# Layer 0's differential queries and keys as seven block products in place of eight

## The chip, the cores and the metric

One Trainium2 chip, one core (a NeuronCore with TensorE, VectorE, ScalarE, GpSimd and SyncE, which issues the loads). The metric is the device time of one execution in microseconds; a kernel's time is the median of its runs.

## The reference

The program is a two-layer transformer block followed by a second block with a recurrent mixer and 16 experts; everything is in float32. Only the input projection of layer 0 is touched. 256 latent tokens and 256 context tokens of width 1024, normed and modulated, are multiplied by one weight matrix of 2304 columns:

```python
p = hx @ w_in            # 256 x 1024 by 1024 x 2304; the same for hc
qa, qb = ab_queries(p_q)             # 512 + 512 columns
ka, va, kb, vb = ab_keys_values(p_kv)  # 128, 128, 512, 512 columns
qa, ka = apply_axial_rope(qa, tab), apply_axial_rope(ka, tab)
qb, kb = rope_diff(qb, tab), rope_diff(kb, tab)
```

`qb` and `kb` are the differential queries and keys: attention over them takes the difference of two softmaxes. Rotary positions are applied to the latent tokens' queries and keys alone. The change touches how `qb` and `kb` are computed for both halves of the tokens.

## The kernel before

Activations lie transposed: a tile `H` of 128 partitions x 8 chunks of the width x 512 tokens (`HALF[0]`, the first 256 columns, are the latent tokens, `HALF[1]` the context). Weights come through `ring`, six slots of 2 MB, loaded by SyncE in the order of the list `jobs`. Each job's `after` is the job whose slot it takes, and SyncE waits until TensorE has counted that job in `weights_used` before it issues the load (lines 2440 to 2448). `used()` puts that count on the first matmul behind the job's work that doesn't close a group.

`pe_ab_in` (line 1184) works through five weight jobs, `("ab_in", 0)` to `("ab_in", 4)`: 512 columns of plain queries, 512 of differential queries, 256 of plain keys and values, 512 of differential keys, 512 of differential values. Behind each of the first four come two jobs of the modulation table (`pe_ada_job`). For each of 13 chunks of 128 columns, `pe_dense` issues eight matmuls of 128 x 128 weights on all 512 tokens into one PSUM bank. `act_ab_in` (ScalarE) copies the bank to `QK[:, cq, :]`. `rotate(cq)` is one matmul on the latent half, by the permutation `perm_ab`, which for a chunk is issued behind the next chunk's matmuls; `dve_rope` (VectorE, lines 1242 to 1244) makes three operations of 256 columns of it. Chunk 4 (the plain keys) is spread by VectorE into `QK` 4 and 5 with four copies (line 1253), and both are rotated behind the value columns of the same job. VectorE takes the chunks strictly in the order of `ROPED`: 0 to 3, 6 to 9, 4, 5, 10 to 13.

PSUM has eight banks. `take` hands out seven of them in turn, whatever the use, and TensorE waits there until the bank's last reader has freed it (`bank_free`). Each engine runs its own list of instructions in order.

The feed-forward part of layer 0 (class `Pairs`, line 920) already computes a product of two blocks of columns by two halves of the tokens with seven block products of four matmuls of 256 columns each: `dve_four` (lines 977 to 980) makes four sums of the activations, `dve_blocks` (lines 987 to 990) four sums of weight blocks for each pair, and VectorE adds the products up (lines 1016 to 1030).

Of the kernel before, what the change touches and what calls it, by code (L numbers as in the profile page):

```python
# [149 lines left out]
def build(nc, A, tab_f, tab_m, vrows, out):  # L150
    es = ExitStack()
    with es:
# [101 lines left out]
        four_ready = Signal(sem("four_ready"))  # L254
        blocks_ready = Signal(sem("blocks_ready"))
        silu_ready = Signal(sem("silu_ready"))
        pair_hid = Signal(sem("pair_hid"))


# [47 lines left out]

        AB_COLS = [(0, 512), (512, 1024), (1024, 1280), (1280, 1792), (1792, 2304)]
        ada_jobs(0, range(4))
        for i, (a, b) in enumerate(AB_COLS):  # L310
            job(("ab_in", i), rows(A["ab_w_in"][0], 0, D, a, b))
            if i < 4:
                ada_jobs(0, range(4 + 2 * i, 6 + 2 * i))
        ada_jobs(1)
        ada_jobs(2)
        for i in range(2):
# [864 lines left out]
        ROPED = [c for _, _, c in AB_CHUNKS[:9]] + [5] + [c for _, _, c in AB_CHUNKS[9:]]  # L1181
        rope_base = roped.plan(len(ROPED))

        def pe_ab_in(pe, pre):
            pe.wait_ge(tables_loaded, 16)
            turn = []

            def rotate(cq):
                b = take(pe, ("rot", cq))
                freed(pe, ("qk", cq))  # L1190
                mm(ps[:, b, 0:TX], ft("perm_ab"), QK[:, cq, 0:TX], True, True, b)

            for jb in range(5):
                n = AB_COLS[jb][1] - AB_COLS[jb][0]
                w = weights(pe, ("ab_in", jb))[:, 0:KD * n].rearrange("p (k n) -> p k n", k=KD)
                for jj, col, cq in AB_CHUNKS:
                    if jj == jb:
                        pe_dense(pe, ("qk", cq), w, col * P, H, T2, pre=pre if cq == 0 else None)
                        turn.append(cq)
                        if len(turn) > 1:  # L1200
                            rotate(turn.pop(0))
                        if cq == 4:
                            place[("qk", 5)] = place[("qk", 4)]
                            turn.append(5)
                if jb in (2, 4):
                    for t in range(4):
                        b = take(pe, ("v", jb, t))
                        width, c0 = (P, P) if jb == 2 else (512, 0)
                        for k in range(KD):
                            mm(ps[:, b, 0:width], H[:, k, t * P:(t + 1) * P], w[:, k, c0:c0 + width], k == 0,  # L1210
                               k == KD - 1, b if k == KD - 1 else None)
                if jb in (2, 3):
                    while turn:
                        rotate(turn.pop(0))
                used()
                if jb == 2:
                    pe_ada_turn(pe, 0, 1)
                if jb < 4:
                    for n in range(4 + 2 * jb, 6 + 2 * jb):
                        pe_ada_job(pe, 0, n)  # L1220
            pe_ada_turn(pe, 0, 2)

        def act_ab_in(c):
            for jb in range(5):
                for jj, col, cq in AB_CHUNKS:
                    if jj == jb and cq != 4:
                        b = full_of(c.eng, ("qk", cq))
                        c.free(S.activation(QK[:, cq, :], ps[:, b, :], ACT.Copy), ("qk", cq))
                if jb in (2, 4):
# [16 lines left out]
        def dve_ab_in(c):  # L1246
            c.eng.wait_ge(tables_loaded, 16)
            for i, cq in enumerate(ROPED):
                if cq == 4:
                    b = full_of(c.eng, ("qk", 4))  # L1250
                    for g in range(2):
# [1256 lines left out]
        def _(dve):  # L2508
# [4 lines left out]
            dve_small(c)  # L2513
            dve_adaln0(c)
            pre0a.dve(c)
            dve_lam(c)
            dve_ab_in(c)
            attn0.dve(c)
# [44 lines left out]
```

## Time and profile before

| | |
|---|---|
| median of 3 runs | 2498.96 us (2498.46 to 2502.54) |
| the profiled execution's own time | 2497.85 us |
| its span | 2496.1 us |
| TensorE busy | 2038.2 us (82%) |
| VectorE busy | 760.5 us (30%) |
| ScalarE busy | 445.4 us (18%) |
| granted clock of TensorE, mean | 0.913 of full |
| data moved | 614.98 MB, mean 246 GB/s |

The span is what the engines' records cover; the execution's own time is 1.75 us longer. Busy shares are means over stages that differ: the input projection of layer 0 lies between 41.9 and 190 us of the span, attention behind it until about 340 us, and from about 1600 us on the experts' weights come in at about 428 GB/s.

### The profile page before, as it was taken

To read this page: it belongs to the slowest core of one execution; us is meant where nothing else is said; L and a number is where in the kernel's file an instruction comes from. 1 tells how busy PE (TensorE), PEld (TensorE's weight loads), DVE (VectorE), ACT (ScalarE), POOL (GpSimd) and SP (SyncE) were. 2 spreads that over 40 slices of the span, in tenths; PEclk is the share of its full clock that TensorE was granted. 3 is DMA by queue.
4 is the path that set the end of the run, shared out by engine and by line. 5 is a ranking of instruction groups with operands and counts; after the bars stand their busy time and mean duration, and the time that the engine had idled before them with its cause. 6 is when DMAs were issued, how large, how long until landed. Compare 5 with 4: busy or idle time off the path is not lost.

```text
span 2496.1 us, 28771 instructions
## 1 busy us (share of the span) xinstructions
PE 2038.2 (82%) x11807; PEld 1281.0 (51%) x11807; DVE 760.5 (30%) x1671; ACT 445.4 (18%) x963; POOL 12.6 (1%) x23
## 2 busy tenths in 40 slices
PE   6998899999999999999999999665655555556565
PEld 3544368888747857899877777222211111111111
DVE  3217745555401556685037522200000000000001
ACT  3004534010101446311033221000000000000000
POOL 0000000000000000000000000000000000000000
PEclk9999999999999999999999989878888788777778
DMA  9557861331321531354522326799999999999997
GB/s 382 203 202 283 323 237 34 102 101 47 86 79 42 151 118 35 130 153 117 203 99 93 135 77 236 302 427 428 427 428 427 428 428 428 428 427 428 427 428 324
DMA packets 181171, 614.98 MB, mean 246 GB/s; under 512 B 26192, under 2 KB 121680, under 8 KB 147248
## 3 DMA queue, kind: packets, MB, share of 16 engines
q1 hardware_dynamic: 180224, 610.38, 62.4%
q0 software_dynamic: 816, 2.76, 0.4%
q8 instruction: 94, 1.54, 0.2%
q14 instruction: 37, 0.30, 0.0%
HBM read 612.06 MB, written 1.05 MB: 246 GB/s over the span
## 4 chain that ended last, share of the span: by engine, by line
PE 59%; DMA 34%; DVE 4%; ACT 2%; issue 1%; SPq 0%; POOL 0%; DVEq 0%; ACTq 0%
PE ps L388 57%; DMA ring<-in_expert_w_up 13%; DMA ring<-in_expert_w_gate 11%; DMA ring<-in_expert_w_down 8%; DMA ring<-in_ab_w_in 1%; PE ps L809 1%; DVE ST L844 1%; DVE X L756 0%; DVE AR L755 0%; ACT AR L862 0%; ACT AR L874 0%; DVE H L707 0%; DVE AR L896 0%; DVE ps L843 0%; PE ps L538 0%
## 5 line engine op out<-in xcount | busy, mean ns | idle before, releaser
L388 PE MATMUL ps<-ring,AR 128*32 128x256 f32 (+2 forms) x4336 | 567.7, 622 | 354.7 <-DMA ring<-in_expert_w_up 129.7
L388 PEld LDWEIGHTS ps<-ring,AR 128*32 128x32 f32 (+1 forms) x4336 | 192.8, 134 | 705.4 <-issue 238.2
L388 PE MATMUL ps<-H,ring 128*128 128x256 f32 (+2 forms) x2240 | 512.4, 387 | 7.9 <-ACT H L693 5.1
L388 PEld LDWEIGHTS ps<-H,ring 128*128 128x128 f32 x2240 | 403.0, 191 | 103.7 <-issue 55.0
L388 PE MATMUL ps<-AR,ring 128*128 128x256 f32 (+2 forms) x1548 | 359.7, 390 | 3.9 <-DVE AR L999 2.9
L388 PEld LDWEIGHTS ps<-AR,ring 128*128 128x128 f32 x1548 | 273.5, 191 | 84.4 <-issue 53.1
L2294 DVE TENSOR_TENSOR AR<-AR,ps 128x512 f32<-128x512 f32 x16 | 11.0, 688 | 583.0 <-PE ps L388 583.0
L388 PE MATMUL ps<-AR 128*128 128x128 f32 (+7 forms) x1200 | 172.6, 336 | 19.1 <-ACT AR L862 8.6
L388 PEld LDWEIGHTS ps<-AR 128*128 128x128 f32 (+4 forms) x1200 | 127.2, 181 | 50.7 <-issue 44.5
L2280 ACT ACTIVATE AR<-ps 128x512 f32<-128x512 f32 x16 | 9.6, 597 | 522.7 <-PE ps L388 522.7
L2311 DVE TENSOR_TENSOR AR<-ps,X 32x256 f32<-32x256 f32 x60 | 25.2, 420 | 253.7 <-PE ps L388 252.1
L388 PE MATMUL ps<-ring,H 128*128 128x512 f32 (+1 forms) x224 | 76.6, 502 | 0.0
L388 PE MATMUL ps<-ring,SC 128*32 128x512 f32 x576 | 69.6, 609 | 2.5 <-DMA ring<-in_ada_w 2.5
L750 DVE TENSOR_TENSOR H<-H 128x256 f32<-128x256 f32 x21 | 8.9, 425 | 200.9 <-ACT H L736 200.9
L388 PE MATMUL ps<-ring 128*128 128x256 f32 x288 | 68.0, 379 | 0.0
L844 DVE TENSOR_REDUCE ST<-ps 128x1 f32<-128x512 f32 (+1 forms) x96 | 57.8, 602 | 25.2 <-PE ps L388 23.1
L862 ACT ACTIVATE AR<-ps,ST 128x512 f32<-128x512 f32 (+1 forms) x96 | 59.1, 616 | 24.2 <-DVE ST L851 21.1
L388 PEld LDWEIGHTS ps<-ring 128*128 128x128 f32 x288 | 54.7, 190 | 7.4
L2286 ACT ACTIVATE AR<-ps 128x512 f32<-128x512 f32 x16 | 9.6, 597 | 268.9 <-PE ps L2249 268.8
L388 PEld LDWEIGHTS ps<-ring,H 128*128 128x128 f32 x224 | 37.5, 191 | 37.8 <-issue 37.7
L388 PE MATMUL ps<-H,AR 128*128 128x128 f32 (+2 forms) x312 | 56.2, 331 | 0.0
L809 PEld LDWEIGHTS ps<-FTAB,AR 128*128 128x128 f32 x272 | 30.0, 142 | 43.6 <-issue 39.6
(297 smaller groups left out, 1447.1 us busy)
## 6 DMA issues: line engine op xcount, KB each, us to landing
ring<-in_expert_w_gate SPq DMA_DIRECT2D x64, 2048.0 KB, 23.3
ring<-in_expert_w_down SPq DMA_DIRECT2D x63, 2048.0 KB, 23.2
ring<-in_expert_w_up SPq DMA_DIRECT2D x61, 2048.0 KB, 23.3
ring<-in_ada_w SPq DMA_DIRECT2D x36, 2048.0 KB, 10.4
ring<-in_ffn_w SPq DMA_DIRECT2D x44, 1024.0 KB, 7.6
ring<-in_w_in SPq DMA_DIRECT2D x12, 2048.0 KB, 7.8
ring<-in_ffn_w SPq DMA_DIRECT2D x16, 1408.0 KB, 7.0
ring<-in_ab_w_in SPq DMA_DIRECT2D x4, 2048.0 KB, 16.0
```

What stands on the lines that cost most here:

```text
L388: m = nc.tensor.matmul(out_, lhsT=lhsT, rhs=rhs, start=start, stop=stop)
L750: ins = V.tensor_tensor(self.SQ(0)[:, self.t], self.SQ(0)[:, self.t], self.SQ(k)[:, self.t], ALU.add)
L809: m = nc.tensor.transpose(ps[:, b, j * P:(j + 1) * P], PR[:, i % 2, u, j * P:(j + 1) * P], ident)
L844: c.step(V.reduce_max(st[:, m:m + 1], ps[:, b, 0:g.nk], axis=AX_X))
L862: c.free(S.activation(PR[:, i % 2, m, 0:g.nk], ps[:, b, 0:g.nk], ACT.Exp, bias=st[:, 2 + m:3 + m], scale=g.scale, accum_out=st[:, 6 + m:7 ...
L2280: c.free(S.activation(GT, ps[:, b, :], ACT.Silu), ("hg", e))
L2286: c.free(S.activation(HT.rearrange("p a b -> p (a b)"), ps[:, b, :], ACT.Copy), ("ht", e))
L2294: c.free(V.tensor_tensor(HS, GT, ps[:, b, :], ALU.mult), ("hu", e))
L2311: ins = V.tensor_tensor(YE[32 * q:32 * q + 32, g, t * TX:(t + 1) * TX], ps[32 * t:32 * t + 32, b, 0:TX], GFR[32 * t:32 * t + 32, t, :], AL ...
```

## The change

The 512 columns of `("ab_in", 1)` and of `("ab_in", 3)` are no longer computed in chunks but in four pairs of chunks (`AB_PAIRS`), chunks 6 and 7, 8 and 9, 10 and 11, 12 and 13. A pair's eight block products (two column blocks x two halves of the width x two halves of the tokens) become seven, each four matmuls of 128 x 128 weights on 256 columns (`pe_ab_pair`). VectorE makes four sums of the activations once (`dve_ab_four`, into the ring slot `ab_held`), four sums of weight blocks for each pair (`dve_ab_blocks`), and seven additions for each pair (`dve_ab_pair`). ScalarE copies only a pair's first product. The slot `ab_held` takes no load between job 1 and job 19, so five slots serve jobs 7 to 18.

```diff
--- before.py
+++ after.py
@@ -254,6 +254,7 @@
         four_ready = Signal(sem("four_ready"))
         blocks_ready = Signal(sem("blocks_ready"))
         silu_ready = Signal(sem("silu_ready"))
+        ab_four, ab_blocks = sem("ab_four"), sem("ab_blocks")
         pair_hid = Signal(sem("pair_hid"))
 
 
@@ -307,10 +308,13 @@
 
         AB_COLS = [(0, 512), (512, 1024), (1024, 1280), (1280, 1792), (1792, 2304)]
         ada_jobs(0, range(4))
+        ab_held = slot_of[job_at["ada", 0, 1]]
+        last_in[ab_held] = job_at["ada", 0, 3] + 10.5
         for i, (a, b) in enumerate(AB_COLS):
             job(("ab_in", i), rows(A["ab_w_in"][0], 0, D, a, b))
             if i < 4:
                 ada_jobs(0, range(4 + 2 * i, 6 + 2 * i))
+        assert job_at["ab_in", 3] == job_at["ada", 0, 3] + 10
         ada_jobs(1)
         ada_jobs(2)
         for i in range(2):
@@ -1181,20 +1185,97 @@
         ROPED = [c for _, _, c in AB_CHUNKS[:9]] + [5] + [c for _, _, c in AB_CHUNKS[9:]]
         rope_base = roped.plan(len(ROPED))
 
+        AB_PAIRS = [(jb, j, cq) for jb, cq0 in ((1, 6), (3, 10)) for j, cq in ((0, cq0), (2, cq0 + 2))]
+        AB_SUMS = [[ar(11264 + 1536 * q + 512 * a, 4, P) for a in range(3)] for q in range(2)]
+        AB_FOUR = [ring[:, ab_held, 1024 * a:1024 * (a + 1)].rearrange("p (k t) -> p k t", k=4) for a in range(4)]
+        AB_X, AB_Y = HALF
+
+        AB_AT = (4, 4, 10, 10)
+
+        def ab_block(p, m, a):
+
+            jb, j, _ = AB_PAIRS[p]
+            w = ring[:, slot_of[job_at["ab_in", jb]], :].rearrange("p (k n) -> p k n", k=KD)
+            return w[:, 4 * a:4 * a + 4, (j + m) * P:(j + m + 1) * P]
+
+        def qk_done(cq):
+
+            for p, (_, _, first) in enumerate(AB_PAIRS):
+                if cq in (first, first + 1):
+                    return ("ab", 2 if cq == first else 4, p)
+            return ("qk", cq)
+
+        def pe_ab_pair(pe, p):
+            T1, T2, T3, T4 = AB_FOUR
+            S1, S2, S4 = AB_SUMS[p % 2]
+            A11, A12, S3, A22 = (ab_block(p, m, a) for m in range(2) for a in range(2))
+            B11, B21, B22 = H[:, 0:4, AB_X], H[:, 4:8, AB_X], H[:, 4:8, AB_Y]
+            for n, A_, B_ in ((1, A11, B11), (2, A12, B21), (6, S2, T2), (7, S3, T3), (5, S1, T1), (4, A22, T4), (3, S4, B22)):
+                b = take(pe, ("ab", n, p))
+                if n == 6:
+                    pe.wait_ge(ab_four, 1)
+                    pe.wait_ge(ab_blocks, p + 1)
+                for k in range(4):
+                    mm(ps[:, b, 0:TX], A_[:, k, :], B_[:, k, :], k == 0, k == 3, b if k == 3 else None)
+
+        def dve_ab_four(c, pre):
+            T1, T2, T3, T4 = AB_FOUR
+            (B11, B12), (B21, B22) = ((H[:, a:a + 4, AB_X], H[:, a:a + 4, AB_Y]) for a in (0, 4))
+            c.eng.wait_ge(weights_used, job_at["ada", 0, 1] + 1)
+            c.eng.wait_ge(h_ready.sem, pre.h + 2 * KD)
+            c.step(V.tensor_tensor(T1, B12, B11, ALU.subtract))
+            c.step(V.tensor_tensor(T2, B22, T1, ALU.subtract))
+            c.step(V.tensor_tensor(T3, B22, B12, ALU.subtract))
+            c.mark(V.tensor_tensor(T4, B21, T2, ALU.subtract), ab_four, 1)
+
+        def dve_ab_blocks(c, p):
+            S1, S2, S4 = AB_SUMS[p % 2]
+            A11, A12, A21, A22 = (ab_block(p, m, a) for m in range(2) for a in range(2))
+            n = job_at["ab_in", AB_PAIRS[p][0]]
+            c.eng.wait_ge(slot_loaded[slot_of[n]], loaded_at[n])
+            c.step(V.tensor_tensor(S1, A21, A22, ALU.add))
+            c.step(V.tensor_tensor(A21, A11, A21, ALU.subtract))
+            c.step(V.tensor_tensor(S2, S1, A11, ALU.subtract))
+            c.mark(V.tensor_tensor(S4, A12, S2, ALU.subtract), ab_blocks, p + 1)
+
+        def dve_ab_pair(c, p):
+
+            cq = AB_PAIRS[p][2]
+            v, u, w, y = QK[:, cq, AB_X], QK[:, cq, AB_Y], QK[:, cq + 1, AB_X], QK[:, cq + 1, AB_Y]
+
+            def product(n):
+                return ps[:, full_of(c.eng, ("ab", n, p)), 0:TX]
+
+            freed(c.eng, ("ab", 1, p))
+            c.free(V.tensor_tensor(u, v, product(6), ALU.add), ("ab", 6, p))
+            c.free(V.tensor_tensor(v, v, product(2), ALU.add), ("ab", 2, p))
+            c.free(V.tensor_tensor(w, u, product(7), ALU.add), ("ab", 7, p))
+            p5 = product(5)
+            c.step(V.tensor_tensor(y, w, p5, ALU.add))
+            c.free(V.tensor_tensor(u, u, p5, ALU.add), ("ab", 5, p))
+            c.free(V.tensor_tensor(w, w, product(4), ALU.add), ("ab", 4, p))
+            c.free(V.tensor_tensor(u, u, product(3), ALU.add), ("ab", 3, p))
+
         def pe_ab_in(pe, pre):
             pe.wait_ge(tables_loaded, 16)
             turn = []
 
             def rotate(cq):
                 b = take(pe, ("rot", cq))
-                freed(pe, ("qk", cq))
+                freed(pe, qk_done(cq))
                 mm(ps[:, b, 0:TX], ft("perm_ab"), QK[:, cq, 0:TX], True, True, b)
 
             for jb in range(5):
                 n = AB_COLS[jb][1] - AB_COLS[jb][0]
                 w = weights(pe, ("ab_in", jb))[:, 0:KD * n].rearrange("p (k n) -> p k n", k=KD)
+                for p, (jj, _, cq) in enumerate(AB_PAIRS):
+                    if jj == jb:
+                        pe_ab_pair(pe, p)
+                        while turn:
+                            rotate(turn.pop(0))
+                        turn += [cq, cq + 1]
                 for jj, col, cq in AB_CHUNKS:
-                    if jj == jb:
+                    if jj == jb and jb not in (1, 3):
                         pe_dense(pe, ("qk", cq), w, col * P, H, T2, pre=pre if cq == 0 else None)
                         turn.append(cq)
                         if len(turn) > 1:
@@ -1222,8 +1303,13 @@
 
         def act_ab_in(c):
             for jb in range(5):
+                for p, (jj, _, cq) in enumerate(AB_PAIRS):
+                    if jj == jb:
+                        b = full_of(c.eng, ("ab", 1, p))
+                        S.activation(QK[:, cq, AB_X], ps[:, b, 0:TX], ACT.Copy).then_inc(bank_free[b], 1)
+                        freed(c.eng, ("ab", 1, p))
                 for jj, col, cq in AB_CHUNKS:
-                    if jj == jb and cq != 4:
+                    if jj == jb and cq != 4 and jb not in (1, 3):
                         b = full_of(c.eng, ("qk", cq))
                         c.free(S.activation(QK[:, cq, :], ps[:, b, :], ACT.Copy), ("qk", cq))
                 if jb in (2, 4):
@@ -1246,6 +1332,13 @@
         def dve_ab_in(c):
             c.eng.wait_ge(tables_loaded, 16)
             for i, cq in enumerate(ROPED):
+                if i in (1, 8):
+                    dve_ab_blocks(c, i // 4)
+                for p in range(len(AB_PAIRS)):
+                    if i == AB_AT[p]:
+                        if p % 2 == 0:
+                            dve_ab_blocks(c, p + 1)
+                        dve_ab_pair(c, p)
                 if cq == 4:
                     b = full_of(c.eng, ("qk", 4))
                     for g in range(2):
@@ -2513,6 +2606,7 @@
             dve_small(c)
             dve_adaln0(c)
             pre0a.dve(c)
+            dve_ab_four(c, pre0a)
             dve_lam(c)
             dve_ab_in(c)
             attn0.dve(c)
```

What stands in each engine's list, with the waits of each row. First TensorE at the two pairs of `("ab_in", 1)`. Before, the last two chunks and the rotations between them (`H` by `ring` is a chunk, `AR` by `FTAB` a rotation):

```order
L388 MATMUL ps<-AR,FTAB 128x256 [waits bank_free6,bank_free2]
L388 MATMUL ps<-H,ring 128x512 [waits bank_free3]
L388 MATMUL ps<-H,ring 128x512 x7
L388 MATMUL ps<-AR,FTAB 128x256 [waits bank_free1,bank_free4]
L388 MATMUL ps<-H,ring 128x512 [waits bank_free5]
L388 MATMUL ps<-H,ring 128x512 x7
L388 MATMUL ps<-AR,FTAB 128x256 [waits bank_free3,bank_free6]
L388 MATMUL ps<-ring,SC 32x512 [waits slot_loaded2]
L388 MATMUL ps<-ring,SC 32x512 x7
```

After, the end of the first pair, rotation 3, and the start of the second pair:

```order
L392 MATMUL ps<-ring 128x256 [waits bank_free4]
L392 MATMUL ps<-ring 128x256 x3
L392 MATMUL ps<-H,AR 128x256 [waits bank_free5]
L392 MATMUL ps<-H,AR 128x256 x3
L392 MATMUL ps<-AR,FTAB 128x256 [waits bank_free4,bank_free6]
L392 MATMUL ps<-H,ring 128x256 [waits bank_free0]
L392 MATMUL ps<-H,ring 128x256 x3
L392 MATMUL ps<-H,ring 128x256 [waits bank_free1]
L392 MATMUL ps<-H,ring 128x256 x3
L392 MATMUL ps<-ring,AR 128x256 [waits ab_blocks,ab_four,bank_free2]
L392 MATMUL ps<-ring,AR 128x256 x3
```

Rotation 3 moved from behind chunk 6 to behind the whole first pair, and the second pair's first matmul waits for bank 0, which the first pair's second product took.

Second, VectorE at the same place. Before, ropes of chunks 3, 6 and 7 (rope: three rows):

```order
L1242 TENSOR_TENSOR AR<-ps,FTAB 128x256 [waits bank_full0,roped]
L1243 TENSOR_TENSOR AR<-AR,FTAB 128x256 [waits bank_free0]
L1244 TENSOR_TENSOR AR<-AR 128x256 [waits dve_step]
L1242 TENSOR_TENSOR AR<-ps,FTAB 128x256 [waits bank_full2,roped]
L1243 TENSOR_TENSOR AR<-AR,FTAB 128x256 [waits bank_free2]
L1244 TENSOR_TENSOR AR<-AR 128x256 [waits dve_step]
L1242 TENSOR_TENSOR AR<-ps,FTAB 128x256 [waits bank_full4,roped]
L1243 TENSOR_TENSOR AR<-AR,FTAB 128x256 [waits bank_free4]
L1244 TENSOR_TENSOR AR<-AR 128x256 [waits dve_step]
```

After, the rope of chunk 3 (its first row waits for bank 6, rotation 3's), the sums of blocks for the second pair, and the first additions of the first pair; the row that waits for `bank_full0` is the one that frees bank 0:

```order
L1328 TENSOR_TENSOR AR<-ps,FTAB 128x256 [waits bank_full6,roped]
L1329 TENSOR_TENSOR AR<-AR,FTAB 128x256 [waits bank_free6]
L1330 TENSOR_TENSOR AR<-AR 128x256 [waits dve_step]
L1236 TENSOR_TENSOR AR<-ring 128x512 [waits slot_loaded2,roped]
L1237 TENSOR_TENSOR ring<-ring 128x4x128 [waits dve_step]
L1238 TENSOR_TENSOR AR<-AR,ring 128x512 [waits dve_step]
L1239 TENSOR_TENSOR AR<-ring,AR 128x512 [waits dve_step]
L1250 TENSOR_TENSOR AR<-AR,ps 128x256 [waits bank_full1,bank_free6,ab_blocks]
L1251 TENSOR_TENSOR AR<-AR,ps 128x256 [waits bank_full0,bank_free1]
```

The sums and additions now stand between the rope of chunk 3 and that of chunk 6.

Third, VectorE at chunk 4. Before, the rope of chunk 9, the copies of chunk 4 and the rope of 4:

```order
L1242 TENSOR_TENSOR AR<-ps,FTAB 128x256 [waits bank_full1,bank_free7]
L1243 TENSOR_TENSOR AR<-AR,FTAB 128x256 [waits bank_free1]
L1244 TENSOR_TENSOR AR<-AR 128x256 [waits dve_step]
L1253 COPY AR<-ps 64x512 [waits bank_full0,roped]
L1253 COPY AR<-ps 64x512 [waits dve_step] x3
L1242 TENSOR_TENSOR AR<-ps,FTAB 128x256 [waits bank_full6,bank_free0]
L1243 TENSOR_TENSOR AR<-AR,FTAB 128x256 [waits bank_free6]
L1244 TENSOR_TENSOR AR<-AR 128x256 [waits dve_step]
```

After (bank 1 is rotation 9's, bank 2 chunk 4's; slot 3 is that of `("ab_in", 3)`):

```order
L1328 TENSOR_TENSOR AR<-ps,FTAB 128x256 [waits bank_full1,bank_free7]
L1329 TENSOR_TENSOR AR<-AR,FTAB 128x256 [waits bank_free1]
L1330 TENSOR_TENSOR AR<-AR 128x256 [waits dve_step]
L1236 TENSOR_TENSOR AR<-ring 128x512 [waits slot_loaded3,roped]
L1237 TENSOR_TENSOR ring<-ring 128x4x128 [waits dve_step]
L1238 TENSOR_TENSOR AR<-AR,ring 128x512 [waits dve_step]
L1239 TENSOR_TENSOR AR<-ring,AR 128x512 [waits dve_step]
L1346 COPY AR<-ps 64x512 [waits bank_full2,ab_blocks]
L1346 COPY AR<-ps 64x512 [waits dve_step] x3
L1328 TENSOR_TENSOR AR<-ps,FTAB 128x256 [waits bank_full2,bank_free2]
```

And TensorE at that place after the change, from chunk 4's matmuls on:

```order
L392 MATMUL ps<-H,ring 128x512 [waits bank_free2,slot_loaded5]
L392 MATMUL ps<-H,ring 128x512 x7
L392 MATMUL ps<-AR,FTAB 128x256 [waits bank_free1,bank_free3]
L392 MATMUL ps<-ring,H 128x128 [waits bank_free4]
L392 MATMUL ps<-ring,H 128x128 [waits bank_free5]
L392 MATMUL ps<-ring,H 128x128 [waits bank_free6]
L392 MATMUL ps<-ring,H 128x128 [waits bank_free0]
L392 MATMUL ps<-AR,FTAB 128x256 [waits bank_free5,bank_free1]
L392 MATMUL ps<-AR,FTAB 128x256 [waits bank_free2]
L392 MATMUL ps<-AR,FTAB 128x256 [waits bank_free2,bank_free3]
```

Rotation 9 moved from behind chunk 4's matmuls to behind the value columns, and ahead of the copies VectorE now has four sums, whose weights must have landed. Rotations 4 and 5 wait for the copies (bank 2).

## Rows read from the trace of the kernel before

**Rows 1.** The page: span, TensorE's busy time, the chain by engine.

```profile
span 2496.1 us, 28771 instructions
...
PE 2038.2 (82%) x11807; PEld 1281.0 (51%) x11807; DVE 760.5 (30%) x1671; ACT 445.4 (18%) x963; POOL 12.6 (1%) x23
...
PE 59%; DMA 34%; DVE 4%; ACT 2%; issue 1%; SPq 0%; POOL 0%; DVEq 0%; ACTq 0%
```

**Rows 2.** The chain that ended last, 30 to 200 us: start us, us, what.

```profile
41.94 82.45 PE ps L388 x292
...
124.82 32.11 PE ps L388 x100
...
157.62 0.14 issue
...
190.72 1.11 PE ps L388 x3
```

**Rows 3.** TensorE in order, 30 to 200 us: start us, us, engine, what.

```profile
83.25 7.03 PE L388 MATMUL ps<-H,ring 128*128 128x512 f32 x16
90.12 0.59 PE L388 MATMUL ps<-AR,FTAB 128*128 128x256 f32 x2
90.55 7.03 PE L388 MATMUL ps<-H,ring 128*128 128x512 f32 x16
...
116.21 7.31 PE L388 MATMUL ps<-ring,H 128*128 128x128 f32 x64
123.36 1.03 PE L388 MATMUL ps<-AR,FTAB 128*128 128x256 f32 x4
...
157.76 0.67 PE L388 MATMUL ps<-AR,FTAB 128*128 128x256 f32 x2 [0.41 <-ACT AR L1228]
```

**Rows 4.** TensorE in order, 454 to 480 us: two products of layer 0's pairs.

```profile
461.42 1.89 PE L388 MATMUL ps<-ring 128*128 128x256 f32 x8
463.14 1.89 PE L388 MATMUL ps<-ring,AR 128*128 128x256 f32 x8
```

**Rows 5.** VectorE by shape, 340 to 560 us: busy us, mean ns, then idle before.

```profile
L990 DVE TENSOR_TENSOR AR<-ring,AR 128x512 f32<-128x512 f32 x10 | 6.9, 693 | 0.3
...
L1016 DVE TENSOR_TENSOR FTAB<-RS,ps 128x256 f32<-128x256 f32 x9 | 3.8, 423 | 15.4 <-PE ps L388 15.4
...
L979 DVE TENSOR_TENSOR ring<-H 128x1024 f32<-128x1024 f32 x1 | 1.2, 1224 | 0.0
```

**Rows 6.** VectorE in order, 34 to 200 us.

```profile
57.89 0.42 DVE L1242 TENSOR_TENSOR AR<-ps,FTAB 128x256 f32<-128x256 f32 x1 [7.05 <-PE ps L388]
...
90.82 0.42 DVE L1242 TENSOR_TENSOR AR<-ps,FTAB 128x256 f32<-128x256 f32 x1 [5.96 <-PE ps L388]
...
117.86 2.86 DVE L1253 COPY AR<-ps 64x512 f32<-64x512 f32 x4
```

**Rows 7.** Loads issued at 34 to 35.5 us: last column, us to landing.

```profile
ring<-in_ab_w_in SPq DMA_DIRECT2D x1, 2048.0 KB, 22.9
```

**Rows 8.** Loads issued at 106 to 107 us.

```profile
ring<-in_ab_w_in SPq DMA_DIRECT2D x1, 2048.0 KB, 9.0
```

**Rows 9.** TensorE busy us (x), then granted clock, in four stretches.

```profile
75.00:105.00 30.00, 30.00 (x84) 1.00 0.44 172
1022.00:1028.00 6.00, 4.77 (x12) 0.52 0.38 126
1262.00:1268.00 6.00, 5.00 (x15) 0.72 0.01 3
1428.00:1434.00 6.00, 5.45 (x13) 0.50 0.32 119
```

**Rows 10.** TensorE in order, 1020 to 1450 us: the gaps ahead of the last three.

```profile
1023.23 18.12 PE L388 MATMUL ps<-H,ring 128*128 128x256 f32 x80 [2.72 <-ACT H L693]
...
1263.00 43.55 PE L388 MATMUL ps<-H,ring 128*128 128x256 f32 x192 [2.35 <-ACT H L693]
...
1428.55 9.84 PE L388 MATMUL ps<-AR 128*128 128x256 f32 x32 [4.14 <-DVE AR L1801]
```

## The prediction

> **What bounds the kernel now.** I read the page first, for who holds the end: TensorE is busy 82% of the span, and the chain that ended last is 59% TensorE and 34% loads, with VectorE at 4% [rows 1]. Shares over the whole span don't price a change in one stage, so I read the chain in order of time. In the input projection it lies on TensorE's matmuls from 41.94 us, and from 124.82 us on again, up to attention at 190.72 us [rows 2]. So in the stage of the change nothing but TensorE decides: each microsecond less of matmuls there is one less at the end, and each microsecond in which TensorE waits is one more. Third, TensorE in order of time gives the price of what goes. One chunk, eight matmuls (each is two records, so x16) of 512 columns, starts at 83.25 and its successor, a rotation, at 90.12: 6.87 us, and the rotation takes 0.43 (90.12 to 90.55) [rows 3]. VectorE has only ropes and copies here, with long idle stretches (7.05 us before the first rope, [rows 6]). What the reader is to ask is therefore when VectorE's new work falls, and who stands behind it.
>
> Nothing later takes the difference up. The ring's loads are released by TensorE's own progress, so what stands behind this stage shifts with it, the stage in which loads dominate included. I take the net of the stage as the net of the kernel.
>
> **The matmuls.** Each pair loses two chunks, 2 x 6.87 = 13.74 us. It gains seven products of four matmuls of 256 columns. The kernel has such products already: one starts at 461.42 and the next at 463.14 [rows 4], 1.72 to 1.73 us each as printed; seven are 12.1 us. Saved: 1.65 us a pair, 6.6 us for four. The weight loads grow from 16 to 28 for each pair, but the 1.73 us of rows 4 contain them. The wait of 0.41 us for ScalarE's copy before the last rotation, at 157.76 [rows 3], also goes, since VectorE has the last pair's parts added up while TensorE is still at its last product. Gain: 7.0 us.
>
> **VectorE's work, where it is covered.** The four activation sums are 128 x 1024 operations of 1.22 us [rows 5], 5 us in all with gaps. They start when the activations are done at about 49 us, and the first rope starts at 57.89 [rows 6]: covered, and the lambda operations behind them with it. If that cover were gone, only the first rope would be late, for which nobody waits. The block sums of the first pair come behind the first rope, at 59.3 us: their weights were issued at 34.4 and landed 22.9 us later [rows 7], at 57.3. The change lets that load wait for one more used job, one of the table jobs before the first weights; I take 1 us later at most, and VectorE has nothing else until the next rotation, 7.3 us (6.87 + 0.43) behind the first. Price 0. The sums and additions of pairs 2 and 3 (the keys) run in step with TensorE: a product comes each 1.73 us and costs VectorE one or two operations of 0.42 [rows 5]. Price 0. The held slot delays loads 7 to 18 by a job each, all needed much later; the tightest is the load of the keys' weights, below.
>
> **First wait, between the two pairs of queries.** The order of the lists shows it. TensorE's second pair starts in bank 0, which the first pair's second product holds. VectorE frees it only behind the rope of chunk 3, whose rotation TensorE now issues after the whole first pair, and behind the second pair's block sums. From the start of that rotation: 0.70 us until VectorE's first operation (rotation at 90.12, rope at 90.82, [rows 3, 6]), 1.38 for the rope (three operations of 0.42 with 0.04 between), four sums at 0.693 + 0.04 = 2.93 [rows 5], two additions at 0.42 + 0.04 = 0.92 [rows 5], and 0.14 from a copy's end to TensorE's start [rows 2]. That is 6.1 us, of which TensorE works 0.43. **It waits 5.6 us.**
>
> **Second wait, at chunk 4.** Rotation 9 now comes behind the value columns instead of before them. In the kernel before, VectorE copied chunk 4 at 117.86, beside the value columns that TensorE computed from 116.21 to 123.36 [rows 3, 6]: hidden. Now VectorE stands before rotation 9 until those columns are done. Then follow the rope of 9, the sums of blocks for the first pair of keys, and the four copies, 2.86 us [rows 6], and only then may rotation 4 start: 0.70 + 1.38 + 2.93 + 0.04 + 2.86 + 0.14 = 8.05 us from the start of rotation 9, less its own 0.43. **TensorE waits 7.6 us.** Are the keys' weights there? They are issued before TensorE starts chunk 4, and VectorE asks for them 6.9 + 0.4 + 7.15 + 0.7 + 1.4 = 16.6 us after that start. A load of this size landed after 9.0 us at that place before [rows 8]; now one other stands just ahead of it, so twice that, 18 us, bounds it from above, less the 1 to 2 us by which the issue is earlier. I take it as covered; rival 4 prices the rest.
>
> **The clock.** In this stage TensorE's granted clock was full (2.4 GHz; 1.00 from 75 to 105 us, [rows 9]). Elsewhere in the trace, gaps sent it to half (1.2 GHz): after a gap of 4.14 us the stretch 1428 to 1434 us had 0.50, after 2.72 us (with one of 1.5 us shortly ahead) 1022 to 1028 had 0.52, after 2.35 us (likewise) 1262 to 1268 had 0.72 [rows 9, 10]. Half of the busy time at half clock is lost: 5.45 / 2 = 2.7 us, about 2.3 us (4.6 us at half) and 1.7 us (3.4 us at half). Both new gaps are longer than the longest of these, so I charge each with their mean, 2.2 us, between 0 (clock stays full) and 3.4 us (a little over the dearest). No row shows a lone gap of 5 to 8 us in this stage.
>
> The Trainium skill, in TensorE: Matmul & The Clock Gate, section "HAM oscillation — how this bites in real kernels", says that a wait for data that is long enough throttles the array, that the next burst starts cold, and that the loss is half of the throttled time. By it both waits are surely priced and the sum is about 2510; by a clock that stays full, which the rows don't exclude for each lone gap, it is 2505.
>
> **The sum.** -7.0 + 5.6 + 7.6 = +6.2 us without the clock, + 2 x 2.2 = +10.6 with it. Against the profiled execution's 2497.85 us that is 2508.5. This execution lies 1.1 us below the median of the runs, 2498.96, so the predicted median is 2509.6. A difference of under 0.2%, 5.0 us, can hardly be told from none by a measurement of this kernel; that is the bound between "same" and the rest.
>
> **Rivals.**
> 1. *Both waits, clock stays full*: +6.2, 2505 us. For it: none of the three gaps of rows 10 stood alone in a long full stretch but the 4.14 us one. Against it: that one did, and the new gaps are longer. Chance 0.10; a third of that falls under 5.0 us.
> 2. *Faster: the waits don't form.* The matmuls go down by 6.6 us and layer 0's feed-forward pairs, with the same sums and additions, run without such gaps (1.72 us from product to product, [rows 4]). This decides if both waits and their clock cost together stay under 2.0 us (7.0 less the 5.0 of the bound); with none at all the time is 2498.96 - 7.0 = 2492. Against it: there no rope or copy stands between a product and its addition, while here the lists put nine operations, 5.2 us of them (1.38 + 2.93 + 0.92), between rotation 3 and the release of bank 0. Chance 0.04.
> 3. *The waits are real but smaller*, because part of VectorE's chain overlaps in a way that I don't see: two thirds of them, with a clock loss of one, gives -7.0 + 8.8 + 2.2 = +4.0, 2503 us. Chance 0.06, most of it "same".
> 4. *The keys' weights come late.* They are released by the table jobs behind the queries. If they take over 17 to 18 us (the load of rows 7 took 22.9 us, with others ahead of it), VectorE stops with the rope of 9 done and copies of chunk 4 behind it; 4 us late is +14.6, 2513.5 us. Against it: at 106 us the load queues are nearly empty, and 9.0 us is the row there. Chance 0.05.
> 5. *The change doesn't do what it says.* The lists show 28 matmuls of 256 columns for each pair in place of 16 of 512, so it does; no chance of its own.
>
> **How the numbers follow.** Forecast, both waits with a fall of the clock in at least one: 0.75, 2507 to 2512 (6.2 and one fall of 1.7, to 6.2 and two of 3.4). With the rivals: slower 0.75 + 0.07 + 0.01 + 0.05 = 0.88, same 0.03 + 0.05 = 0.08, faster 0.04. The range takes in the forecast's own and rival 1, with a microsecond or two more on either side, since the runs of before differ by 4 us among themselves: 2503.5 to 2514. Outside are rival 2, most of rival 3 and the dearer half of 4, some 0.12.
>
> **What would show it.** In the profile after: a product each 1.73 us in the four pairs; one gap of TensorE of about 5.6 us near 88 us of the span, released by VectorE's second addition; one of about 7.6 us near 126 us, released by the copies of chunk 4; no gap between the pairs of keys; granted clock below 1 behind one or both; the values of `("ab_in", 4)` starting 6 to 11 us later than before. If both gaps are missing, the reading of the lists is wrong; if they are there and the time is unchanged, something later had slack that I denied.

## The result and the profile after

The changed kernel takes 2511.2 us (median of 5 runs, 2510.99 to 2514.92); the kernel before, with two more runs beside it, 2502.09 us (2498.46 to 2502.54). The ratio is 1.0047 with a 95% interval of 1.0036 to 1.0058: slower by 0.47%, some 9 to 14.5 us. The two medians alone lie 9.1 us apart, at the lower end of that, since the five runs of the kernel before fall into two groups (2498.5 to 2499.0 and 2502.1 to 2502.5). 2509.6 us was forecast. The profiled execution took 2511.0 us, with a span of 2509.2 us, 13.1 us more than before.

First the page of the changed kernel.

```profile
span 2509.2 us, 29036 instructions
...
PE 2037.5 (81%) x11903; PEld 1303.6 (52%) x11903; DVE 788.6 (31%) x1719; ACT 442.1 (18%) x959; POOL 12.6 (1%) x23
...
PE 59%; DMA 33%; DVE 5%; ACT 2%; issue 1%; SPq 0%; POOL 0%; DVEq 0%; ACTq 0%
```

Against [rows 1] there are 96 more matmul records but no more busy time on TensorE, and the chain gives VectorE 5% instead of 4%. The shares say little more. Next TensorE in order of time, from the first pair of queries to the values (start us, us, engine, what, and in brackets the idle time before it and who ended it).

```profile
75.83 3.72 PE L392 MATMUL ps<-H,ring 128*128 128x256 f32 x16
79.39 1.89 PE L392 MATMUL ps<-ring,AR 128*128 128x256 f32 x8
81.11 1.89 PE L392 MATMUL ps<-ring 128*128 128x256 f32 x8
...
88.02 0.59 PE L392 MATMUL ps<-AR,FTAB 128*128 128x256 f32 x2
93.94 6.42 PE L392 MATMUL ps<-H,ring 128*128 128x256 f32 x16 [5.32 <-DVE AR L1251]
...
120.76 7.31 PE L392 MATMUL ps<-ring,H 128*128 128x128 f32 x64
127.90 0.60 PE L392 MATMUL ps<-AR,FTAB 128*128 128x256 f32 x2
135.90 2.05 PE L392 MATMUL ps<-AR,FTAB 128*128 128x256 f32 x4 [7.40 <-DVE AR L1346]
...
172.77 27.73 PE L392 MATMUL ps<-ring,H 128*128 128x512 f32 x64
```

The products at 79.39 and 81.11 are 1.72 us apart, as in [rows 4]. Then two gaps stand out. The second pair's first matmuls start at 93.94 in place of 88.45 (88.02 and the rotation's 0.43), released by the addition of line 1251. Rotation 4 starts at 135.90 in place of 128.33, released by the copies of line 1346. The view counts idle time from the modelled end of the last matmul, so it prints 5.32 and 7.40 where 5.5 and 7.6 us are lost. Between the two pairs of keys there is no gap: the first one's last product starts at 153.57 and the second pair at 155.29, 1.72 us later. Behind the first gap x16 takes 6.42 us, which took 3.72 at 75.83.

What fills a gap is read from the chain of waits; here the first one (start us, us, what).

```profile
88.72 0.44 DVE AR L1328
...
89.18 0.43 DVE AR L1329
...
89.64 0.43 DVE AR L1330
...
90.10 0.70 DVE AR L1236
...
90.83 0.70 DVE ring L1237
...
91.55 0.70 DVE AR L1238
...
92.28 0.70 DVE AR L1239
...
93.01 0.43 DVE AR L1250
...
93.46 0.43 DVE AR L1251
...
93.94 34.58 PE ps L392 x176
```

Nine operations of VectorE, end to end: the rope of chunk 3 (88.72), the four block sums for the second pair (90.10), two additions for the first (93.01); the last frees the bank.

The second gap likewise, VectorE in order of time, and the load of the keys' weights, issued between 112 and 113 us (last column: us to landing):

```profile
128.61 0.42 DVE L1328 TENSOR_TENSOR AR<-ps,FTAB 128x256 f32<-128x256 f32 x1 [5.51 <-PE ps L392]
...
129.99 0.69 DVE L1236 TENSOR_TENSOR AR<-ring 128x512 f32<-128x512 f32 x1
...
132.17 0.69 DVE L1239 TENSOR_TENSOR AR<-ring,AR 128x512 f32<-128x512 f32 x1
132.89 2.86 DVE L1346 COPY AR<-ps 64x512 f32<-64x512 f32 x4
```

```profile
ring<-in_ab_w_in SPq DMA_DIRECT2D x1, 2048.0 KB, 11.3
```

The rope of chunk 9 (128.61), the four sums (129.99) and the four copies (132.89) stand end to end as well. The weights had landed by 124.3 us, over 5 us before VectorE asked for them.

The granted clock around both gaps (busy us, records, clock, load engines' share, GB/s):

```profile
86.00:88.00 2.00, 2.00 (x11) 1.00 0.96 397
...
94.00:96.00 2.00, 2.00 (x5) 0.50 0.00 0
...
98.00:100.00 2.00, 2.00 (x8) 0.64 0.00 0
100.00:102.00 2.00, 2.00 (x11) 1.00 0.00 0
...
136.00:138.00 2.00, 2.00 (x6) 0.50 0.04 8
...
140.00:142.00 2.00, 2.00 (x20) 0.90 0.23 41
```

Full up to each gap, half (0.50) for about 5 us behind each, full again. Records in 2 us fall from 11 to 5 behind the first gap.

The start of the last values, 161.93 us before, is now 172.77: +10.8 us. The other 2.3 us of the span come behind it (below). Since executions differ by a few microseconds ahead of the change, I measure the stage from the first matmul on `("ab_in", 1)` to the first of those values: 86.08 us before (75.85 to 161.93) and 96.94 now (75.83 to 172.77). The last column is the rest, from the start of the values to the end of the span.

| kernel | stage, us | its gaps, as printed | rest, us |
|---|---|---|---|
| before | 86.08 | 0.41 | 2334.2 |
| before, once more | 86.08 | 0.41 | 2335.6 |
| held slot alone | 86.08 | 0.41 | 2334.7 |
| changed | 96.94 | 5.32, 7.40 | 2336.4 |
| changed, once more | 95.16 | 5.32, 7.39 | 2336.2 |
| order at the queries | 88.40 | 7.39 | 2336.4 |
| block sums behind the copies | 93.67 | 5.32, 4.49 | 2337.4 |
| order at the keys | 85.87 | 5.32 | 2335.0 |
| both orders | 78.85 | none | 2334.4 |
| matmuls in the waits | 92.08 | none (filled) | 2335.4 |

### The profile page after: what moved, and what is told of

The parts are those of the page before. It is cut to its first block, busy times and chain, and to the rows that moved or that the text cites. A ratio compares the mean times of both kernels' runs of the same rounds, so it can differ in the third digit from the quotient of the medians.

```text
span 2509.2 us, 29036 instructions
## 1 busy us (share of the span) xinstructions
PE 2037.5 (81%) x11903; PEld 1303.6 (52%) x11903; DVE 788.6 (31%) x1719; ACT 442.1 (18%) x959; POOL 12.6 (1%) x23
## 4 chain that ended last, share of the span: by engine, by line
PE 59%; DMA 33%; DVE 5%; ACT 2%; issue 1%; SPq 0%; POOL 0%; DVEq 0%; ACTq 0%
PE ps L392 57%; DMA ring<-in_expert_w_up 13%; DMA ring<-in_expert_w_gate 11%; DMA ring<-in_expert_w_down 8%; PE ps L813 1%; DMA ring<-in_ada_w 1%; DVE ST L848 1%; DVE X L760 0%; DVE AR L759 0%; ACT AR L866 0%; ACT AR L878 0%; DVE H L711 0%; PE ps L542 0%; DVE AR L900 0%; DVE ps L847 0%
## 5 line engine op out<-in xcount | busy, mean ns | idle before, releaser
L392 PE MATMUL ps<-ring,AR 128*32 128x256 f32 (+2 forms) x4400 | 580.2, 616 | 357.1 <-DMA ring<-in_expert_w_up 130.4
L392 PEld LDWEIGHTS ps<-ring,AR 128*32 128x32 f32 (+1 forms) x4400 | 205.7, 134 | 706.5 <-issue 236.1
L392 PE MATMUL ps<-H,ring 128*128 128x256 f32 (+3 forms) x2176 | 473.1, 376 | 13.2 <-DVE AR L1251 5.3
L392 PEld LDWEIGHTS ps<-H,ring 128*128 128x128 f32 (+1 forms) x2176 | 392.4, 192 | 84.0 <-issue 27.9
L392 PE MATMUL ps<-ring 128*128 128x256 f32 x352 | 83.2, 379 | 0.0
L392 PEld LDWEIGHTS ps<-ring 128*128 128x128 f32 x352 | 66.9, 190 | 9.1
L392 PE MATMUL ps<-H,AR 128*128 128x256 f32 (+2 forms) x344 | 63.8, 336 | 0.0
L392 PEld LDWEIGHTS ps<-H,AR 128*128 128x128 f32 (+1 forms) x344 | 53.2, 189 | 5.1 <-issue 0.5
## 6 DMA issues: line engine op xcount, KB each, us to landing
ring<-in_ada_w SPq DMA_DIRECT2D x36, 2048.0 KB, 11.3
```

The costliest lines, as they stand in the source:

```text
L392: m = nc.tensor.matmul(out_, lhsT=lhsT, rhs=rhs, start=start, stop=stop)
```

## The experiments

Each edit is against the changed kernel unless said otherwise. The kernel before had medians of 2500.1 us (22 runs) beside the first four, 2500.46 us (18) beside the next two and 2501.26 us (13) beside the last two.

### The order at the queries

```diff
@@ -1207,3 +1207,3 @@
 
-        def pe_ab_pair(pe, p):
+        def pe_ab_pair(pe, p, between):
             T1, T2, T3, T4 = AB_FOUR
@@ -1213,2 +1213,4 @@
             for n, A_, B_ in ((1, A11, B11), (2, A12, B21), (6, S2, T2), (7, S3, T3), (5, S1, T1), (4, A22, T4), (3, S4, B22)):
+                if n == 6:
+                    between()
                 b = take(pe, ("ab", n, p))
@@ -1272,3 +1274,6 @@
                     if jj == jb:
-                        pe_ab_pair(pe, p)
+                        def between():
+                            while turn and jb in (1,):
+                                rotate(turn.pop(0))
+                        pe_ab_pair(pe, p, between)
                         while turn:
@@ -1334,7 +1339,7 @@
             for i, cq in enumerate(ROPED):
-                if i in (1, 8):
-                    dve_ab_blocks(c, i // 4)
+                if i in (1, 2, 8):
+                    dve_ab_blocks(c, (1, 2, 8).index(i))
                 for p in range(len(AB_PAIRS)):
                     if i == AB_AT[p]:
-                        if p % 2 == 0:
+                        if p == 2:
                             dve_ab_blocks(c, p + 1)
```

> The changed kernel with another order at the pairs of queries only: pending rotations are issued between a pair's second and third product, and the second pair's block sums are made behind the rope of chunk 2. Theory (the first wait is VectorE's chain between rotation 3 and the release of bank 0): the gap of 5.3 us between the two pairs is gone, with it the half clock behind it (2.9 us); the value columns of ab_in 4 start at 172.8 - 5.5 - 2.9 = 164.4 us, the second gap stays at 7.4 us, time about 2502.5 us against the kernel before's 2501 or so. Rival (the time goes into seven products and sums as such, not into their order): the start stays within 2 us of 172.8 and the time at 2511.

2503.16 us, ratio to the kernel before 1.0013 (1.0004 to 1.0022). TensorE in order of time:

```profile
79.16 3.72 PE L392 MATMUL ps<-H,ring 128*128 128x256 f32 x16
...
130.93 2.05 PE L392 MATMUL ps<-AR,FTAB 128*128 128x256 f32 x4 [7.39 <-DVE AR L1351]
...
167.56 27.73 PE L392 MATMUL ps<-ring,H 128*128 128x512 f32 x64
```

No gap is left at the queries; the second stands as before. The absolute start of the values is 167.56 us and not 164.4, but this execution came to the first pair 3.3 us later (79.16 us). The stage itself is 88.40 us, 8.5 less than 96.94, where 5.5 + 2.9 = 8.4 was expected, and the median is 8.0 us under that of the changed kernel. The theory holds; the rival, under which nothing moves, falls. In this run's VectorE list the second pair's sums stand behind the rope of chunk 1, not of chunk 2 as the expectation has it. They and the rotations were moved together, so whether one of the two moves would do alone isn't shown.

### The block sums behind the copies

```diff
@@ -1334,4 +1334,4 @@
             for i, cq in enumerate(ROPED):
-                if i in (1, 8):
-                    dve_ab_blocks(c, i // 4)
+                if i == 1:
+                    dve_ab_blocks(c, 0)
                 for p in range(len(AB_PAIRS)):
@@ -1347,2 +1347,3 @@
                             (c.free(ins, ("qk", 4)) if g + h == 2 else c.step(ins))
+                    dve_ab_blocks(c, 2)
                 dve_rope(c, rope_base + i, QK[:, cq, 0:TX], ("rot", cq), TMP, ft("cos_ab"), ft("sin_ab"))
```

> The changed kernel with one move on VectorE alone: the four block sums for the first pair of keys stand behind the four copies of chunk 4 and not ahead of them. Theory (TensorE waits exactly for the length of VectorE's list from rotation 9 to the last copy): the second gap falls by the four sums, 2.9 us, from 7.4 to 4.5 us, the first stays at 5.3; half clock behind it still 2 to 3 us; time 2508 us. Rival (TensorE waits for the weights of the keys to land, not for VectorE): the gap stays above 7 us. Second rival (the copies' bank is not what rotation 4 waits for): the gap stays.

2508.13 us, ratio 1.0035 (1.0021 to 1.0048).

```profile
94.30 6.60 PE L392 MATMUL ps<-H,ring 128*128 128x256 f32 x16 [5.32 <-DVE AR L1251]
...
133.54 1.30 PE L392 MATMUL ps<-AR,FTAB 128*128 128x256 f32 x4 [4.49 <-DVE AR L1346]
```

The second gap is 4.49 us in place of 7.40: shorter by 2.91, four sums of 0.69 us and their spacing. So TensorE waits for the length of VectorE's list, and the second rival, a gap that stays, falls. Late weights are not ruled out by the shorter gap, since VectorE would have waited for them within the sums that were moved; what rules them out is the profile of the changed kernel, in which they had landed by 124.3 us and the sums began at 129.99, right behind the rope.

### The order at the keys

```diff
@@ -1280,3 +1280,3 @@
                         turn.append(cq)
-                        if len(turn) > 1:
+                        while len(turn) > 1:
                             rotate(turn.pop(0))
@@ -1334,4 +1334,4 @@
             for i, cq in enumerate(ROPED):
-                if i in (1, 8):
-                    dve_ab_blocks(c, i // 4)
+                if i == 1:
+                    dve_ab_blocks(c, 0)
                 for p in range(len(AB_PAIRS)):
@@ -1347,2 +1347,3 @@
                             (c.free(ins, ("qk", 4)) if g + h == 2 else c.step(ins))
+                    dve_ab_blocks(c, 2)
                 dve_rope(c, rope_base + i, QK[:, cq, 0:TX], ("rot", cq), TMP, ft("cos_ab"), ft("sin_ab"))
```

> As the run before this, and rotation 9 back directly behind rotation 8, ahead of the value columns. Theory: VectorE does the rope of 9 and the copies beside the value columns, the second gap is gone with its half clock; 172.8 - 7.6 - 2.3 = 162.9 us for the start of ab_in 4's value columns, first gap unchanged at 5.3; time about 2501 us. Rival (order is not the cause): 2511 us.

2501.28 us, ratio 1.0006 (0.9997 to 1.0015).

```profile
94.86 5.14 PE L392 MATMUL ps<-H,ring 128*128 128x256 f32 x16 [5.32 <-DVE AR L1251]
...
162.62 27.73 PE L392 MATMUL ps<-ring,H 128*128 128x512 f32 x64
```

The second gap is gone, and values start at 162.62 us (162.9 expected; so close partly by chance, since this execution came to the first pair 0.9 us late and made it up below). The stage is shorter by 11.1 us, 1.2 more than 7.6 + 2.3: behind the first gap the matmuls took 5.14 us here and 6.42 in the changed kernel, so the same gap cost 1.3 us less of clock. With one gap left the kernel can't be told from the one before.

### Both orders

This joins the edit at the queries and the edit at the keys; the block sums are now made behind the ropes of chunks 0 and 1 and behind the copies of chunk 4.

> Both orders mended: no gap above 1 us between 76 us and attention, clock full there. Theory: only the gain of the matmuls is left, 7.0 us against the kernel before (its value columns of ab_in 4 at 161.9 start at 155 us), time 0.28% below the kernel before, about 2494 to 2495 us. Rival (sums and additions on VectorE, or the held slot, cost TensorE time by themselves): products of over 1.73 us each, or a time within 2 us of the kernel before.

2491.48 us (2490.76 to 2495.51, 6 runs), ratio 0.9969 (0.9958 to 0.9981): faster than both kernels. 2494 to 2495 us was expected; the median came out lower, 8.6 us under the kernel before in place of 7.0; 7.0 lies within the interval (4.8 to 10.5 us).

```profile
76.01 3.72 PE L392 MATMUL ps<-H,ring 128*128 128x256 f32 x16
79.57 0.59 PE L392 MATMUL ps<-AR,FTAB 128*128 128x256 f32 x2
...
92.09 1.03 PE L392 MATMUL ps<-AR,FTAB 128*128 128x256 f32 x4
...
112.22 1.03 PE L392 MATMUL ps<-AR,FTAB 128*128 128x256 f32 x4
...
154.86 27.73 PE L392 MATMUL ps<-ring,H 128*128 128x512 f32 x64
```

Rotations stand inside the pairs now (79.57, 92.09) and behind chunk 4 (112.22); not one gap from 76 to 155 us, and no row of this stretch has a bracket. The products between are 1.73 us apart as before (80.00, 81.73, 83.45). The stage is 78.85 us, 7.2 under the kernel before; 7.0 was the gain worked out, 6.6 for the matmuls and 0.4 for the wait behind ScalarE's copy. The rival by which the sums, additions or the slot cost TensorE time themselves falls.

### The held slot alone

Of the kernel before, only the ring is changed:

```diff
@@ -309,2 +309,4 @@
         ada_jobs(0, range(4))
+        ab_held = slot_of[job_at["ada", 0, 1]]
+        last_in[ab_held] = job_at["ada", 0, 3] + 10.5
         for i, (a, b) in enumerate(AB_COLS):
```

> The kernel before with nothing changed but the ring: one slot takes no load between job 1 and job 19. Theory (the held slot costs nothing, loads 7 to 18 come later but in time): no wait of TensorE on a load behind 60 us, time within 0.1% of the kernel before. Rival (five slots are too few in this stage): TensorE waits for ab_in or ada loads between 60 and 200 us, and the time is 2 us or more above the kernel before.

2500.52 us, ratio 1.0001 (0.9991 to 1.001). The stage is 86.08 us, to the hundredth that of the kernel before, and its one gap is the 0.41 us behind ScalarE's copy, as in [rows 3]; no load is waited for. The held slot costs nothing.

### Matmuls in the waits

The waits stay; TensorE is kept busy in them by matmuls whose results nobody reads (they are extra work, no part of the computation is left out). So that the first 12 stay ahead of VectorE's last addition for the first pair, they and not the pair's last product now report that bank full.

```diff
@@ -1217,4 +1217,10 @@
                     pe.wait_ge(ab_blocks, p + 1)
+                late = (p, n) == (0, 3)
                 for k in range(4):
-                    mm(ps[:, b, 0:TX], A_[:, k, :], B_[:, k, :], k == 0, k == 3, b if k == 3 else None)
+                    mm(ps[:, b, 0:TX], A_[:, k, :], B_[:, k, :], k == 0, k == 3, b if k == 3 and not late else None)
+
+        def pe_fill(b, n):
+            for _ in range(n):
+                m = nc.tensor.matmul(ps[:, b, TX:T2], lhsT=ft("perm_ab"), rhs=H[:, 0, 0:TX], start=True, stop=True)
+            return m
 
@@ -1266,2 +1272,8 @@
                 mm(ps[:, b, 0:TX], ft("perm_ab"), QK[:, cq, 0:TX], True, True, b)
+                if cq == 3:
+                    b = place["ab", 3, 0][0]
+                    pe_fill(b, 12).then_inc(bank_full[b], 1)
+                if cq == 9:
+                    freed(pe, ("rot", 8))
+                    pe_fill(place["rot", 8][0], 17)
 
```

> The changed kernel with idle matmuls in its two waits: 12 of 128 x 256 behind rotation 3 (5.2 us) and 17 behind rotation 9 (7.3 us), into halves of PSUM banks that nobody reads; what is computed is unchanged. Theory (behind each gap TensorE's clock is at half for a while because of the gap): both waits stay as long, but granted clock 1.00 from 60 to 180 us, the products behind them 1.73 us each, the start of ab_in 4's value columns at 172.8 - 2.9 - 2.3 = 167.6 us (within 0.5), time about 2506 us. Rival (the slow stretch behind a gap is something else, VectorE's reads of PSUM beside TensorE's writes or loads): the first products behind the gap stay slow and the start stays at 172 to 173 us.

2506.91 us, ratio 1.0025 (1.0015 to 1.0035), 4.3 us under the changed kernel, 5.7 under its second measurement (2512.65, below).

```profile
88.48 0.59 PE L392 MATMUL ps<-AR,FTAB 128*128 128x256 f32 x2
88.91 5.34 PE L1224 MATMUL ps<-H,FTAB 128*128 128x256 f32 x24
94.40 3.72 PE L392 MATMUL ps<-H,ring 128*128 128x256 f32 x16
97.96 1.89 PE L392 MATMUL ps<-ring,AR 128*128 128x256 f32 x8
...
118.52 7.31 PE L392 MATMUL ps<-ring,H 128*128 128x128 f32 x64
125.67 0.60 PE L392 MATMUL ps<-AR,FTAB 128*128 128x256 f32 x2
...
133.66 1.10 PE L392 MATMUL ps<-AR,FTAB 128*128 128x256 f32 x4
...
168.37 27.73 PE L392 MATMUL ps<-ring,H 128*128 128x512 f32 x64
```

```profile
60.00:190.00 130.00, 129.79 (x599) 1.00 0.52 204
```

From rotation 3 to the second pair 5.92 us, as in the changed kernel (88.02 to 93.94), and from rotation 9 to rotation 4 7.99 us against 8.00: the waits are unchanged. But the clock is 1.00 throughout, and the first two products behind the wait take 3.56 us (94.40 to 97.96) as elsewhere. From the release to the next landmark: 94.40 to 118.52 is 24.12 us, against 26.82 (93.94 to 120.76), 2.7 less; 133.66 to 168.37 is 34.71, against 36.87, 2.2 less. So 4.9 us of the loss come from the clock that the gaps sent down, and it is TensorE's idleness that does it: with VectorE and the loads as they were, filling the gaps keeps the clock up.

### Both kernels once more

> The changed kernel, unedited, profiled once more. Behind the input projection it lost another 2 to 3 us in its first profile, while the clock was at half in two stretches of attention (290 to 300 and 313 to 330 us). Theory (attention has enough short gaps that the clock falls in some executions and not in others): the stage before 172.8 us repeats within 0.5 us, gaps of 5.3 and 7.4 us included, and the half-clock time between 200 and 345 us differs from the first profile's. Rival (the change itself causes the loss in attention, by loads or banks that lie otherwise): the same two stretches at half clock again.

> The kernel before, unedited, profiled once more, beside the run above. Theory: value columns of ab_in 4 start at 161.9 us again, within 1 us; granted clock between 190 and 345 us not the same as in its first profile, where it fell once. Rival (attention's clock belongs to the kernel): the clock falls once at the same place.

The changed kernel again: 2512.65 us, ratio 1.0052 (1.0035 to 1.0069), values at 172.62 us, the same gaps, and a stage of 95.16 us, 1.8 less than in its first profile: behind the first gap 5.25 us in place of 6.42, the rest behind the second. The kernel before again: 2501.1 us, stage 86.08 us, values at 163.66 us; it was late by 1.7 us already at 77.58 us, ahead of the change, so the half microsecond or so expected of such starts is too narrow. The clock in attention, first for the kernel before, first and second profile, then for the changed kernel, likewise:

```profile
230.00:345.00 115.00, 98.26 (x787) 1.00 0.90 336
```

```profile
230.00:345.00 115.00, 99.17 (x770) 0.97 0.88 331
```

```profile
230.00:345.00 115.00, 97.16 (x720) 0.96 0.87 330
```

```profile
230.00:345.00 115.00, 97.52 (x720) 0.96 0.87 329
```

The first profile of the kernel before is the one in which the clock stayed full there; in its second it fell. In the changed kernel it fell in both, somewhat more. So part of the extra 2.3 us of the first pair of profiles is chance of the execution that I measured against: in the second pair of profiles the spans differ by 9.5 us (2508.8 and 2499.3) and the starts of the values by 9.0. The rival that the same stretches fall again held for the changed kernel, and that they belong to the kernel did not hold for the kernel before.

Another part is not chance. These windows begin at a fixed time, while the changed kernel comes to attention some 10 us later; counted from the start of the values, the ten profiles fall into two groups. Here are the 20 us that begin 120 us behind that start, first in the changed kernel, then with the order at the keys:

```profile
292.77:312.77 20.00, 15.37 (x122) 0.93 0.63 225
```

```profile
282.62:302.62 20.00, 14.57 (x124) 1.00 0.71 256
```

The clock is 0.93 in all five profiles with rotation 9 behind the value columns (the changed kernel twice, the order at the queries, the block sums behind the copies, the matmuls in the waits) and 0.99 or 1.00 in the five others. The rest behind the start of the values is 2336.4 us in the mean of the first five and 2334.8 in that of the others, with a small overlap (2335.4 and 2335.6). So about 1.6 us go with the order at the keys, lost behind the stage and not in it. They don't come from the held slot, which is in both groups; by what way the order reaches attention no run here shows.

## Why the prediction was right

By its own steps:

- **The stage is TensorE's alone, and nothing later takes the difference up.** Right but for a remainder. The start of the values moved by 10.8 us and the end by 13.1; with both orders mended by -7.1 and -6.8 (2489.3 against 2496.1). Nothing takes the difference up, but about 1.6 us are added behind the stage, for which the sum has no term.
- **Matmuls, -6.6 us, and the 0.4 us wait.** Right: 1.73 us for each product, and a stage 7.2 us shorter with nothing in the way (both orders).
- **VectorE's sums and additions covered elsewhere, held slot free.** Right. Both are in the kernel with both orders, which has no gap, and the slot alone has a ratio of 1.0001.
- **First wait 5.6 us.** 5.5 us by starts. The chain of waits lists the operations in the order in which they were added up. The edit at the queries removed it. Rival 3, waits of two thirds, falls with both.
- **Second wait 7.6 us.** 7.6 us. Both parts of it were moved apart: the sums are 2.9 us of it, and the rest goes with rotation 9. Rival 4, late weights for the keys, falls by the profile: the load took 11.3 us where 18 was the bound, and the sums began without a wait for it.
- **Clock, 2.2 us for each.** 2.7 and 2.2 us, 4.9 in all against 4.4, in the first profile; 3.1 in the second (a stage 1.8 us shorter with the same gaps). The rival in which the clock stays full falls. The rule of the Trainium skill (TensorE: Matmul & The Clock Gate, section "HAM oscillation — how this bites in real kernels") by which both waits would surely be priced agrees here: clock 0.50 behind both. The run with matmuls in the waits shows it to be the idleness.
- **Sum.** +10.6 us forecast. The stage gave +10.9 (96.94 - 86.08), and +9.1 in the second profile. The two medians measured side by side lie 9.1 us apart, those of the second measurement 11.4 (2512.65 and 2501.26), and the ratio's interval is 9 to 14.5. That the sum fits so well is in part luck: the clock behind the gaps cost 4.9 us once and 3.1 the other time against 4.4, and the 1.6 us behind the stage, which it leaves out, go the other way.

What the prediction did not see is that attention itself is close to a fall of the clock, so that one execution of each kernel gives their difference only to some 2 to 3 us, and that it spends more time at half clock with rotation 9 behind the value columns. It treated the stage behind the change as a constant.

## What to carry to other kernels

When work moves from the engine that bounds a stage to one that idles, the second engine's busy share is not the question: ask, for each bank or buffer that the first engine takes next, how many operations stand in the second one's list before the one that frees it. Here 0.8% of the time was at stake between two orders of the same instructions: 2511.2 us, and 2491.5 us with rotations issued before the work that delays them and sums made before or behind, never between, the release and its waiter. Waits of 4.5 us and more on TensorE cost more than their length here, since the clock fell behind each.

## What the runs showed of the hardware

A lone gap of TensorE of 4.49 us or more in a long full stretch sent the granted clock to half each time here (eight gaps in five profiles: the changed kernel twice, the order at the queries, the block sums behind the copies, the order at the keys), and what it cost differs from one execution to the next for the same gap: the 16 records behind the first one took 6.42, 6.60, 5.14 and 5.25 us in four profiles, 3.72 without a gap, so 1.4 to 2.9 us. Filling both gaps with matmuls on columns that nobody reads gave 4.3 us back in the median, 4.9 in the stage, though TensorE had more work.
